# Even column pieces, a reversed second frame, one convolution step per tap, and hand-loaded tables in a two-layer decoder kernel

### Which function is being tuned?

```python
def mixer_a(u, w_in, conv_w, conv_b, ln_g, ln_b, w_out):       # D 1024, 2048 channels, 31 taps
    a, b, z = jnp.split(u @ w_in, 3, axis=-1)
    glu = a * jax.nn.sigmoid(b)
    y = causal_depthwise_conv(glu, conv_w)
    y = jax.nn.silu(layernorm(y + conv_b, ln_g, ln_b))
    return (y * jax.nn.silu(z)) @ w_out

def reference(x, p, ...):
    h = x + mixer_a(rmsnorm(x, norm_g[0]), ...)
    h = h + jax.nn.sigmoid(rmsnorm(h, ple_norm_g[0]) @ w_ple_gate[0]) * (p[0] @ w_ple_proj[0])
    k, v = split(rmsnorm(h, kv_norm_g) @ w_kv)                 # k: RMSNorm per head, partial rotary
    h = h + mixer_b(rmsnorm(h, norm_g[1]), ..., k, v)          # 3 dilations, 16 heads of 64, gated
    return h + jax.nn.sigmoid(rmsnorm(h, ple_norm_g[1]) @ w_ple_gate[1]) * (p[1] @ w_ple_proj[1])
```

### What was edited?

The second frame is stored in reversed order, so the kept 704 columns lie side by side and are cut into two pieces of 352, one PSUM bank each, in place of 512 and 192. Each frame's buffer of the convolution holds, behind its 512 columns, 16 halo columns and 192 of the other frame, copied by ScalarE, so a tap is one step of 720 columns over two PSUM banks; GpSimd's and ScalarE's taps likewise. Eleven gate blocks trail in place of ten. In the LayerNorm stage ScalarE does its first steps ahead of and between the gate evacuations, and rounds a block to its high half three blocks later than before. ScalarE's function tables are loaded by hand, only where the set held differs, with one set for Ln and Exp. In the attention the values are weighed for a pair of heads at once, with the values stationary, and the gate is turned and copied in place of the output.

```diff
+HALO = PAD
+RUN = OWN + HALO + OTHER
-TRAIL = 10
+TRAIL = 11
+BEFORE_HI = 3
...
-    positions = np.concatenate([positions[1::SPLIT], positions[0::SPLIT]])
+    positions = np.concatenate([positions[1::SPLIT], positions[0::SPLIT][::-1]])
...
-        CONV = (psum[:, 6 * BANK:6 * BANK + OWN], psum[:, 7 * BANK:7 * BANK + OTHER])
+        CONV = psum[:, 6 * BANK:6 * BANK + RUN]
...
         def tap(par, j):
             back = TAPS - 1 - j
-            near, far = PAD - back // 2, PAD - (back + 1) // 2
-            own, other = (0, 1) if back % 2 == 0 else (1, 0)
-            return (glu[:, par, own, near:near + OWN], glu[:, par, other, far + FAR:far + OWN])
+            return glu[:, par, back % 2, PAD - back // 2:PAD - back // 2 + RUN]
...
             def dense(ap):
-                return [(ap[:, 0:OWN], 0, OWN), (ap[:, OWN:NK], OWN, OTHER)]
+                return [(ap[:, h * HK:(h + 1) * HK], h * BANK, HK) for h in range(2)]
...
-                gemm(n, acc, U_hi, U_lo, slots, each=...).then_inc(gemm_done, 1)
+                gemm(n, acc, U_hi, U_lo, dense, each=...).then_inc(gemm_done, 1)
...
-            def weigh_values(s):
+            def weigh_values(pair):
...
                 for t, (t0, tn) in enumerate(TOKENS):
-                    last = pe.matmul(PVO[s % 2], probT[0:tn, s % 2, t * P:(t + 1) * P],
-                                     v_tile(t)[0:tn, s * HEAD:(s + 1) * HEAD], ...)
+                    last = pe.matmul(PVO, v_tile(t)[0:tn, pair * P:(pair + 1) * P],
+                                     probT[0:tn, :, t * P:(t + 1) * P], ...)
...
+            def tables(name):
+                if held[0] != name:
+                    act.preload_act_table_set(name)
+                    held[0] = name
...
+            def halo(c):
+                act.wait_ge(glu_ready, 2 * (c + 1))
+                act.activation(glu[:, c % 2, 0, PAD + OWN:PAD + RUN], glu[:, c % 2, 1, FAR:PAD + OWN],
+                               ACT.Copy).then_inc(glu_halo, 1)
+                act.activation(glu[:, c % 2, 1, PAD + OWN:PAD + RUN], glu[:, c % 2, 0, FAR - 1:PAD + OWN - 1],
+                               ACT.Copy).then_inc(glu_halo, 1)
...
-                    for src, dst in zip(tap(c % 2, k), pieces(prod[:, g % 2, :])):
-                        act.activation(dst, src, ACT.Copy, scale=vec(V_CW + c * TAPS + k)).then_inc(prod_ready, 1)
+                    act.activation(prod[:, g % 2, :], tap(c % 2, k), ACT.Copy,
+                                   scale=vec(V_CW + c * TAPS + k)).then_inc(prod_ready, 1)
...
-            for i in range(TRAIL - STATS_AT, TRAIL - 1):
-                z_out(Z_LAST[i], (GZ, GB)[i % 2])
-            for c in range(AHEAD):
-                ln_silu(c)
-
-            for c in range(CT):
-                ln_hi(c)
-                if c + AHEAD < CT:
-                    ln_silu(c + AHEAD)
-                if c == 1:
-                    z_out(Z_LAST[-1], (GZ, GB)[(TRAIL - 1) % 2])
-                if c + AHEAD in LEAD_AT:
-                    weights_hi(LEAD_AT[c + AHEAD])
+            ln_silu(0)
+            ln_silu(1)
+            z_trail(Z_AFTER[0])
+            ln_silu(2)
+            for c in range(CT + BEFORE_HI):
+                if c == AHEAD:
+                    z_trail(Z_AFTER[1])
                 if c + 2 < CT:
+                    act.wait_ge(yz_ready, c + 1)
                     z_load(c + 2)
+                if c + AHEAD < CT:
+                    ln_silu(c + AHEAD)
+                done = c - BEFORE_HI
+                if done >= 0:
+                    ln_hi(done)
+                    if done == 1:
+                        z_trail(Z_AFTER[2])
+                    if done + AHEAD in LEAD_AT:
+                        weights_hi(LEAD_AT[done + AHEAD])
...
                 for t in range(MAIN):
                     j = SIDE + t
-                    for h, (src, acc, first, last) in enumerate(zip(
-                            tap(c % 2, j), CONV, pieces(part[:, c % 2, :]), pieces(Y[:, c, :]))):
-                        if t:
-                            dve.wait_ge(conv_step, done + 2 * (t - 1) + h + 1)
-                        step = dve.scalar_tensor_tensor(out=acc if t < MAIN - 1 else last, in0=src,
-                                                        scalar=vec(V_CW + c * TAPS + j), in1=acc if t else first,
-                                                        op0=ALU.mult, op1=ALU.add)
-                        step.then_inc(conv_step if t < MAIN - 1 else y_ready, 1)
+                    src, acc = tap(c % 2, j), CONV if t else part[:, c % 2, :]
+                    if t:
+                        dve.wait_ge(conv_step, done + t)
+                    if t < MAIN - 1:
+                        dve.scalar_tensor_tensor(out=CONV, in0=src, scalar=vec(V_CW + c * TAPS + j), in1=acc,
+                                                 op0=ALU.mult, op1=ALU.add).then_inc(conv_step, 1)
+                    else:
+                        for dst, s, a in zip((Y[:, c, 0:OWN], Y[:, c, NK - 1:OWN - 1:-1]), own_other(src), own_other(acc)):
+                            dve.scalar_tensor_tensor(out=dst, in0=s, scalar=vec(V_CW + c * TAPS + j), in1=a,
+                                                     op0=ALU.mult, op1=ALU.add).then_inc(y_ready, 1)
...
-            ln_gate(0)
-            ln_gate(1)
-            for c in range(CT):
+            for c in range(CT + BEFORE_HI):
+                if c < CT:
+                    ln_gate(c)
                 if c + AHEAD < CT:
                     ln_norm(c + AHEAD)
-                ln_low(c)
-                if c + 2 < CT:
-                    ln_gate(c + 2)
+                if c >= BEFORE_HI:
+                    ln_low(c - BEFORE_HI)
```

More of the change, by code:

```diff
@@ L126 @@
 HI_WITH_KEY = {m: [n for n in ACT_HI if B_KQ <= n <= AT_KQ["q", 1, 3] and with_key(n) == m] for m in range(PAIRS)}
-TRAIL_LOW = {2 * AHEAD - 1 + i * AHEAD: n for i, n in enumerate(Z_LAST[TRAIL - STATS_AT:])}
+Z_AFTER = Z_LAST[TRAIL - STATS_AT:]
+TRAIL_LOW = {2 * AHEAD - 1 + i * AHEAD: n for i, n in enumerate(Z_AFTER)}
 LEAD_AT = {AHEAD + (KT * (j + 1) - 1) // LEAD + 2: B_OUTA + PARTS + j for j in range(2 * LEAD - PARTS)}
@@ L232, in build @@
         assert (KT + 3) * S <= CT * NK
[L234 to L238, removed]
+        glu = at("glu", [P, 2, SPLIT, PAD + RUN], F32, H_AT)
+        part_at = H_AT + 2 * SPLIT * (PAD + RUN) * 4
+        part = at("part", [P, 2, RUN], F32, part_at)
+        sum_sq = at("sum_sq", [P, NK], F32, part_at + 2 * RUN * 4)
+        assert part_at + 2 * RUN * 4 + ROW <= U_AT
+        prod = at("prod", [P, 2, RUN], F32, u1_lo_at)
+        assert 2 * RUN <= PK * NK + PK * P
         sum_y = GLU
-        mean_sq = prod[:, 0, :]
+        mean_sq = part[:, 0, 0:NK]
         z_buf = (cos, sin)
@@ L313, in build @@
         PT = psum[:, 4 * BANK:4 * BANK + TILES * P]
-        PVO = [bank(7)[:, k * HEAD:(k + 1) * HEAD] for k in range(2)]
-        OT = bank(7)[:, 2 * HEAD:2 * HEAD + P]
+        PVO = bank(7)[:, 0:2 * P].rearrange("p (h n) -> p h n", h=2)
+        GT = bank(7)[:, 2 * P:3 * P]
         OUT = (bank(6), bank(0))
@@ L333, in build @@
         n_log, n_root, n_tmp, n_hi, n_lo = (sem(s) for s in ("n_log", "n_root", "n_tmp", "n_hi", "n_lo"))
-        sig_ready, glu_ready, glu_pad, conv_step, y_ready = (
-            sem(s) for s in ("sig_ready", "glu_ready", "glu_pad", "conv_step", "y_ready"))
+        sig_ready, glu_ready, glu_pad, glu_halo, conv_step, y_ready = (
+            sem(s) for s in ("sig_ready", "glu_ready", "glu_pad", "glu_halo", "conv_step", "y_ready"))
         z_ready, z_stored = sem("z_ready"), sem("z_stored")
@@ L581, in add_stat @@
             def add_stat(lhsT, squares, acc, start, stop, signal):
-                n = squares.shape[-1]
-                for lo, hi in ((0, BANK), (BANK, n)):
-                    last = pe.matmul(acc[:, lo:hi], lhsT, squares[:, lo:hi], start=start, stop=stop,
+                for h in range(2):
+                    last = pe.matmul(acc[:, h, :], lhsT, squares[:, h, :], start=start, stop=stop,
                                      skip_group_check=True)
@@ L652, in _ @@
                 for m in range(LEAD):
-                    if k == 0 and ACC[m] == Z_BANKS[(TRAIL - 1) % 2]:
+                    if k == 0 and ACC[m] == LAST_Z:
                         pe.wait_ge(z_ready, CT)
@@ L797, in turn_probs, with turn_gates @@
                 last.then_inc(pt_ready, 1)
-            def weigh_values(s):
[L801 to L805, removed]
+            def weigh_values(pair):
+                pe.wait_ge(pt_copied, 2 * pair + 2)
+                pe.wait_ge(gt_copied, pair + 1)
+                if pair:
+                    pe.wait_ge(o_done, 2 * pair)
                 for t, (t0, tn) in enumerate(TOKENS):
-                    last = pe.matmul(PVO[s % 2], probT[0:tn, s % 2, t * P:(t + 1) * P],
-                                     v_tile(t)[0:tn, s * HEAD:(s + 1) * HEAD], start=t == 0, stop=t == TILES - 1,
```

(105 more changed lines are left out.)

139 lines of the change are left out of this document (80 added, 59 removed).

### Where does the old version spend its time?

The page is one execution under the profiler, slowest core; times in us unless marked ns, Lnnn a source line. Parts: engine busy times, 40 slices in busy tenths (PEclk is TensorE's granted clock), DMA queues, the critical chain, the costliest instruction groups (busy, mean ns, idle before and its releaser), DMA issues.

```text
span 1093.6 us, 13337 instructions; the slowest of 8 cores (1087.0 to 1093.6 us)
## 1 busy us (share of the span) xinstructions
PE 1037.0 (95%) x5014; PEld 834.6 (76%) x5014; DVE 771.1 (71%) x1203; ACT 516.8 (47%) x738; POOL 631.6 (58%) x356
## 2 busy tenths in 40 slices
PE   6889999999999999999799999899999997999997
PEld 4668888788887888887677888788778885667653
DVE  3978999999999999993894102866310588776730
ACT  5664546456554564624552002423213667787623
POOL 1358788789797897968883544445443255565200
PEclk7999999999999999999899999999999998898997
DMA  7402111112111212236453121121121233333650
GB/s 219 155 20 78 52 59 52 58 39 71 53 58 39 71 39 72 85 130 216 132 152 110 59 77 59 39 78 59 58 62 54 58 97 115 115 116 116 205 161 19
DMA packets 27999, 95.93 MB, mean 88 GB/s; under 512 B 3360, under 2 KB 3872, under 8 KB 27808
## 3 DMA queue, kind: packets, MB, share of 16 engines
q1 hardware_dynamic: 22032, 77.33, 23.2%
q10 hardware_dynamic: 5904, 17.76, 5.2%
HBM read 88.79 MB, written 6.29 MB: 87 GB/s over the span
## 4 chain that ended last, share of the span: by engine, by line
PE 54%; DVE 26%; POOL 8%; issue 6%; ACT 4%; DMA 2%; SPq 0%; DVEq 0%; ACTq 0%; POOLq 0%
PE psum L565 36%; DVE psum L1375 14%; PE psum L711 6%; POOL part L477 5%; PE psum L823 3%; PE psum L747 2%; PE psum L784 2%; PE psum L807 2%; PE psum L585 2%; DVE Y L1400 2%; POOL W_lo L444 2%; DMA W_raw<-in_w 2%; DVE XN L1289 1%; DVE prob L1524 1%; PE psum L796 1%
## 5 line engine op out<-in xcount | busy, mean ns | idle before, releaser
L565 PE MATMUL psum<-U,W_hi 128*128 128x512 f32 (+1 forms) x1536 | 389.1, 376 | 20.7 <-DVE U L1294 6.6
L444 POOL TENSOR_TENSOR W_lo<-W_raw,W_hi 128x1024 fp32r<-128x1024 f32 x121 | 304.9, 2526 | 176.2 <-ACT W_hi L901 173.7
L1375 DVE SCALAR_TENSOR_TENSOR psum<-glu,vecs,psum 128x512 f32<-128x512 f32 (+1 forms) x672 | 331.9, 582 | 0.0
L565 PEld LDWEIGHTS psum<-U,W_hi 128*128 128x128 f32 x1536 | 271.1, 190 | 78.0 <-issue 9.8
L477 POOL TENSOR_TENSOR part<-part,prod 128x704 f32<-128x704 f32 x112 | 195.4, 1745 | 70.8 <-ACT prod L976 61.6
L565 PE MATMUL psum<-U,W_lo 128*128 128x512 f32 (+1 forms) x768 | 224.1, 373 | 0.0
L565 PEld LDWEIGHTS psum<-U,W_lo 128*128 128x128 f32 x768 | 136.0, 190 | 26.1
L976 ACT ACTIVATE prod<-glu,vecs 128x512 f32<-128x512 f32 x224 | 115.5, 581 | 78.3 <-POOL part L477 78.3
L565 PE MATMUL psum<-UK,W_hi 128*128 128x512 f32 (+1 forms) x512 | 121.8, 340 | 13.3 <-ACT TMP L990 6.3
L901 ACT ACTIVATE W_hi<-W_raw 128x1024 fp32r<-128x1024 f32 x91 | 94.1, 1051 | 10.0 <-DMA W_raw<-in_w 7.6
L565 PE MATMUL psum<-UK,W_lo 128*128 128x512 f32 (+1 forms) x384 | 98.5, 337 | 0.0
(11 more groups left out here) (199 smaller groups left out, 1467.3 us busy)
## 6 DMA issues: line engine op xcount, KB each, us to landing
W_raw<-in_w SPq DMA_DIRECT2D x122, 512.0 KB, 3.5
W<-in_w SPq DMA_DIRECT2D x18, 512.0 KB, 6.6
z_dram<-TMP ACTq DMA_DIRECT2D x16, 352.0 KB, 2.2
cos<-z_dram ACTq DMA_DIRECT2D x8, 352.0 KB, 3.3
sin<-z_dram ACTq DMA_DIRECT2D x8, 352.0 KB, 3.4
H<-in_xkT ACTq DMA_DIRECT2D x1, 2816.0 KB, 13.3
XF<-in_xT ACTq DMA_DIRECT2D x4, 512.0 KB, 12.7
XF<-in_xT SPq DMA_DIRECT2D x4, 512.0 KB, 17.2
```

The lines of the kernel that those rows point to most:

```text
L444: pool.tensor_tensor(W_lo[:, n % PARTS, :], W_raw[:, n % RAWS, :], W_hi[:, n % PARTS, :].bitcast(F32), ALU.subtract).then_inc(w_split, 1)
L565: last = pe.matmul(acc[:, to:to + n_cols], w[:, n % PARTS, cols], xs, start=start and j == 0, stop=stop and j == 2)
L1375: step = dve.scalar_tensor_tensor(out=acc if t < MAIN - 1 else last, in0=src, scalar=vec(V_CW + c * TAPS + j), in1=acc if t else first, op ...
```

### How long did it take before?

| what | before |
|---|---|
| time, median of 3 runs (lowest to highest) | 1108.06 us (1094.38 to 1146.91) |
| the profiled execution's own time | 1095.45 us |
| its span (slowest core; the cores 1087.0 to 1093.6) | 1093.6 us |
| TensorE busy | 1037.0 us, 95% |
| VectorE busy | 771.1 us, 71% |
| GpSimd busy | 631.6 us, 58% |
| ScalarE busy | 516.8 us, 47% |
| chain that ended last | TensorE 54%, VectorE 26%, GpSimd 8% |

### What did the forecast say?

TensorE, busy 95% of the span, was taken to bound the end, with VectorE close behind in the convolution. Terms: 1094 - 13 - 28 - 10 - 14 - 10 = 1019; predicted 1022 us, between 988 and 1058.

### Did it help?

Run time went down by 1.0%.

The changed kernel takes 1085.91 us (median of 5 runs, 1084.75 to 1088.27), a ratio of 0.990 to the kernel before, 95% interval 0.9862 to 0.9938. It is 1% faster, where 7% was forecast, and lies outside the stated 988 to 1058 us. In some later executions, of the kernel before too, some cores showed a lower granted clock (mostly 6 and 7, near 0.95) and took some 10 us longer or more, so the times given for the experiments are medians of the other executions (of the kernel before, beside the first four experiments 1093.6 us and beside the last two 1094.9), while the ratios and intervals take in those near 0.95 too.

A forecast was written before the change was run, and what follows sets the result against it.

The forecast's parts named there:

- the even cut: 704-column products on TensorE, 2 x 352 for 512 + 192: pair 295 to 312 ns, some 1 us less for each of 50.
- the new LayerNorm order: Between statistics and lead products: ScalarE starting LayerNorm's steps ahead of the gate evacuation, and the later split, give 14 us.
- the single convolution step: Convolution on VectorE: one 720-column step per tap at perhaps 0.95 us against 0.99, about 0.9 us per channel, 10 us.
- the gates ahead of the LayerNorm statistics: Products of the 13 gates before the statistics, cut evenly, save 13 us.
- later products: Some 28 products after the statistics, where the chain is TensorE's, cut evenly, save 28 us.
- Tables and the values by pairs: Keys and attention: tables loaded once and values weighed by pairs give 10 us; TensorE idles 7.6 us from 850 to 950.
- The path to the slower side: Convolution: each tap waits for the previous full result; at 1.25 us a tap, 92 us added, 1136 us; slower had chance 0.03.

The follow-up runs named there:

- the first four experiments: Changed kernel with ScalarE's two LayerNorm steps swapped (1076.4 us), LayerNorm stage in its old order (1076.8), products cut 512 + 192 (1101.7), key products in 176-column pieces (1108.5).
- the last two: Changed kernel with two convolution steps per tap on VectorE again (1087.2 us), and with ScalarE's function tables loaded automatically again (1088.6 us).

### Why was the prediction wrong?

The kernel became 1% faster (1085.9 us, ratio 0.990) and not 7%, because the even cut, counted at 41 us, was worth some 16, the new LayerNorm order had the wrong sign, and the single convolution step and the tables were close to nothing. Main cause: the even cut of the products is worth some 16 us (with the columns cut into 512 + 192 again alone, the kernel took 1101.7 us), and the new order of the LayerNorm stage takes 9 of them away (with that stage alone in its order of before, 1076.8 us). The terms also sum to 1019 us, and 1022 was stated; nothing stands for the 3 us between.

- **The even cut, said to save 1 us per product and 41 us at the end.** The mechanism was right and the size wrong. It counted 13 us for the gates ahead of the LayerNorm statistics and 28 for later products. The prediction let the columns of a matmul stream in proportion to the 227 ns of a 512-column one, or faster, and so gave an even pair 295 to 312 ns against 339. It left out that a part of the 227 ns does not depend on the columns: 352 columns take 162 ns, and the even pair 323. A product gained 0.37 to 0.5 us, half of what was counted or less. That the small piece is held by something else than streaming was right: key products in pieces of 176 columns took 111 ns a piece, and 227 + 111 is the old pair of the keys. The Trainium skill ("TensorE: Matmul & The Clock Gate", LDWEIGHTS) has a 128-column weight load take its columns over 1.2 in ns, 107; by that the floor would be the weight load, and the 111 ns come near it; no run here tells it from another fixed cost, and the trace's own records of weight loads, 192 ns each in that run, overlap one another. The same page's gap for an isolated matmul at full clock (Back-to-back issue gap), columns over 2.4 plus 2.5 ns, gives 149 ns for 352 columns; these streams, where each matmul has its own weight load, have 162, and the trace decides. The stages made of products, from the end of the lead (the three output blocks that start during LayerNorm) to the keys, gained 13.3 us where 28 were counted. Ahead of the statistics the gain was also counted where VectorE sets the pace: with the old cut put back alone a convolution channel took the same 25.21 us, and the statistics began 4.2 us later, not 13. So the step that failed is the size of a product's gain, and in the convolution that it would show at all.

- **The LayerNorm stage, said to gain 14 us.** The sign was wrong: it took 101.9 us and not 92.5. ScalarE did start early, as forecast: VectorE's first gate step came 11.3 us behind the statistics and not 23.4. But the first low half, for which TensorE waits, came 29.1 us behind them, and 28.8 before: a wait of 5.2 us for a gate block's transfer and the split three blocks later had used the head start up. Then every iteration had a handshake: ScalarE takes SiLU of block c+3, which needs VectorE's norm of just then, ahead of rounding block c-3 to its high half, for which VectorE waits. That cost VectorE 1.72 us a block in 9 of 11 blocks, 19.4 in all (before: 1.2), and TensorE 15.0 us of idle time in the lead (before: 3.1). With only these two steps of ScalarE swapped, the wait fell to 6.8 us and the kernel took 1076.4 us. The step that failed was to read the reordering as an earlier start and not to go through one iteration's waits on both engines.

- **One convolution step per tap, said to gain 10 us.** It gained nothing that the runs tell from zero: with two steps per tap put back alone the kernel took 1087.2 us, 1.3 more, and a channel 25.17 us against 25.21. The prediction priced a tap at 0.95 us, with an exposed wait on top of 0.88 us, against 0.99 for a pair. But the row of 0.88 us was another operation, an addition of 704 columns into SBUF; the lone step, a multiply-add of 720 columns into PSUM, takes 973 ns, and 35 ns of idle time, 1.008 us in all. That step's own duration was the mis-sized term. The pair is as quick since its steps are independent and overlap: 748 and 415 ns of duration took 988 together. The path to the slower side, an exposed wait, was there at 35 ns and not at the 0.26 us that it would have needed.

- **Tables and the values by pairs, said to gain 10 us.** The step that failed was to take less work on ScalarE for a shorter path. With automatic loads put back alone the kernel took 1088.6 us: the loads are worth 2.7 us, not clear of the noise. ScalarE's busy time fell from 516.8 to 452.7 us, but in the keys products follow one another, and in the attention the stretch from the keys to the last gate product even grew by 1.6 us. The idle time of 7.6 us from 850 to 950 us, on which the prediction leaned, stood mostly before one instruction that waited for VectorE (6.4 us), and that wait is still there (6.2 us). In the attention TensorE now also waits 5.9 us in all for VectorE's product of the gate with the weighed values (before, 2.3 us for ScalarE's copy of the output). What the values by pairs do was not run by itself.

- **The end.** The last product took 14.0 us and not 17.1, with a granted clock of 0.94 in place of 0.88 over the last 54 us. The prediction had nothing on it, and its cause was not tested.

Taken one at a time from the changed kernel, the parts sum to 15.8 - 9.1 + 1.3 + 2.7 = 10.7 us of gain; the measured one, between the two profiled executions, is 1095.45 - 1085.91 = 9.5. That the two are near is no proof for the parts that were not run alone: the values by pairs, the eleventh trailing block and the end.

### What carries over to other kernels?

Before a matmul is cut differently, measure its time at two sizes: a fixed part and a floor per matmul, and not columns alone, decide what an even cut gives; and count the gain only in stages where no other engine sets the pace. When steps are reordered between two engines, write one iteration of both queues down side by side and look for a wait that each has for the other; doing more ahead helps only if the queue's next instruction doesn't wait for what the other engine has just begun. Two independent accumulations in turn can be as fast as one that is wider, as here, 0.988 against 1.008 us a tap. Price a step by a row of the same operation and the same destination.

### What did the runs show that was not expected?

A matmul in these streams of fp32r products takes 227 ns at 512 columns, 162 at 352 and 111 at 176, all at a granted clock of 1.00 (the 2.4 GHz level): cutting pieces of 352 in two doubled the matmuls and made a key product 38% longer, from 7.76 to 10.69 us.

TensorE's idle gaps in the LayerNorm stage came with a lower granted clock as well: 0.83 from 520 to 540 us in both kernels, and 0.91 from 540 to 560 in the changed one, where before, without gaps in that stretch, it was 1.00.
